# Expert results as 80 whole rows in one scatter, and the input transposes moved into the up projection

**Profiler page.** One profiled execution on the slowest core, in us unless ns is written; L12 is line 12 of the kernel. 1 busy time (PEld: TensorE's weight loads), 2 busy tenths in 40 slices (PEclk: granted clock), 3 DMA queues, 4 the chain that ended last, 5 costly groups with the idle time before them and its releaser, 6 DMA issues.

```text
span 1343.9 us, 26217 instructions
## 1 busy us (share of the span) xinstructions
PE 1280.9 (95%) x11083; PEld 573.2 (43%) x11083; DVE 274.6 (20%) x807; ACT 189.3 (14%) x411; POOL 160.3 (12%) x193
## 2 busy tenths in 40 slices
PE   6999959999999999999999999999999999999993
PEld 5774433444444444444444443444343343434431
DVE  6265261111111111111111111111111111111111
ACT  6052111010101010101010101010010101010102
POOL 2100000111111111111111111101011111111110
PEclk9999978999999999999999999999999999999996
DMA  8112538999999999999999999999999999999984
GB/s 262 60 64 90 194 127 306 388 387 387 386 386 386 388 386 387 388 389 389 388 388 389 390 389 390 386 386 386 384 378 386 386 383 379 388 386 383 388 321 139
DMA packets 129633, 454.98 MB, mean 339 GB/s; under 512 B 8503, under 2 KB 16056, under 8 KB 129614
## 3 DMA queue, kind: packets, MB, share of 16 engines
q1 hardware_dynamic: 117006, 430.60, 82.8%
q0 software_dynamic: 12608, 24.12, 8.1%
HBM read 434.83 MB, written 19.87 MB: 338 GB/s over the span
## 4 chain that ended last, share of the span: by engine, by line
PE 76%; DMA 18%; DVE 2%; SPq 2%; ACT 1%; issue 1%; POOLq 0%; POOL 0%; DVEq 0%; ACTq 0%
PE bank L1232 39%; PE bank L1241 20%; DMA ring<-in_w_gate 17%; PE bank L1152 4%; PE bank L996 4%; PE bank L1064 2%; PE bank L1016 2%; SPq L353 1%; PE bank L1023 1%; PE bank L1213 1%; PE bank L1196 1%; PE bank L1089 0%; DVE ring L718 0%; PE bank L1100 0%; DMA sums<-y_both,to_row 0%
## 5 line engine op out<-in xcount | busy, mean ns | idle before, releaser
L1232 PE MATMUL bank<-ring,x_cols 128*64 128x512 f32 x2080 | 464.4, 598 | 9.4 <-DMA ring<-in_w_gate 9.4
L1232 PEld LDWEIGHTS bank<-ring,x_cols 128*64 128x64 f32 x2080 | 143.2, 137 | 289.9 <-issue 268.1
L1241 PE MATMUL bank<-ring,x_cols 128*32 128x256 f32 x4160 | 237.9, 380 | 0.0
L1232 PE MATMUL bank<-ring,act_cols 128*64 128x512 f32 x1024 | 226.8, 595 | 0.0
L1241 PEld LDWEIGHTS bank<-ring,x_cols 128*32 128x32 f32 x4160 | 128.5, 110 | 89.8 <-issue 11.0
L517 POOL TENSOR_TENSOR pace<-steps 1x1 f32<-1x1 f32 x67 | 13.9, 208 | 1098.7 <-ACT y_both L666 793.4
L921 DVE TENSOR_REDUCE token_f<-bank 128x2 f32<-128x4 f32 x34 | 5.5, 163 | 668.6 <-PE bank L1196 668.6
L1232 PEld LDWEIGHTS bank<-ring,act_cols 128*64 128x64 f32 x1024 | 70.7, 137 | 141.1 <-issue 139.8
L1241 PE MATMUL bank<-ring,act_cols 128*32 128x256 f32 x2048 | 117.1, 380 | 0.0
L658 ACT ACTIVATE act_cols<-bank 128x512 f32<-128x512 f32 x32 | 19.1, 597 | 519.3 <-PE bank L996 519.3
L1241 PEld LDWEIGHTS bank<-ring,act_cols 128*32 128x32 f32 x2048 | 63.3, 110 | 64.4 <-issue 26.0
(11 more groups left out here) (200 smaller groups left out, 707.0 us busy)
## 6 DMA issues: line engine op xcount, KB each, us to landing
ring<-in_w_gate SPq DMA_DIRECT2D x66, 2048.0 KB, 19.5
ring<-in_w_up SPq DMA_DIRECT2D x64, 2048.0 KB, 17.1
ring<-in_w_down SPq DMA_DIRECT2D x64, 2048.0 KB, 25.3
ring<-in_w_in SPq DMA_DIRECT2D x2, 2048.0 KB, 17.1
ring<-in_w_out SPq DMA_DIRECT2D x2, 2048.0 KB, 8.3
bias_use<-bias_rows SPq DMA_DIRECT2D x196, 6.0 KB
hx<-in_x SPq DMA_DIRECT2D x4, 512.0 KB, 4.2
sums<-hx SPq DMA_DIRECT2D x4, 512.0 KB, 3.2
```

The lines of the kernel that those rows point to most:

```text
L1232: mm(main[MAIN * h:MAIN * (h + 1), :], cols[:, n, 0:MAIN], unit_tile(u)[:, k, h * PAIR:(h + 1) * PAIR], start=bool(ahead_of_bias) and n == ...
L1241: i = mm(side[32 * j:32 * j + 32, 0:QUARTER], cols[:, n, MAIN:PAD], unit_tile(u)[:, k, j * QUARTER:(j + 1) * QUARTER], start=False, stop=n ...
```

**Old kernel.**

| what | before |
|---|---|
| time, median of 3 | 1345.52 us |
| the profiled execution: time / span | 1345.61 / 1343.9 us |
| TensorE busy (PE) | 1280.9 us, 95% |
| VectorE / ScalarE / GpSimd busy | 274.6 / 189.3 / 160.3 us |
| DMA: bytes, mean rate | 454.98 MB, 339 GB/s |
| chain that ended last | PE 76%, DMA 18% |
| one expert, from act transposes to act transposes (714.67 to 748.72 us) | 34.05 us |

**Computes.**

```python
def expert_block(args):
    toks, e = args
    xb = h_pad[toks]
    gate = jnp.minimum(xb @ w_gate[e] + b_gate[e], SWIGLU_LIMIT)
    up = jnp.clip(xb @ w_up[e] + b_up[e], -SWIGLU_LIMIT, SWIGLU_LIMIT)
    glu = gate * jax.nn.sigmoid(SWIGLU_ALPHA * gate)
    return ((up + 1.0) * glu) @ w_down[e] + b_down[e]
...
y_buf = y_buf.reshape(P, D) * gate_buf[:, None].astype(h.dtype)
return jax.ops.segment_sum(y_buf, tok_buf, num_segments=N + 1)[:N]
```

**Patch.** The two result tiles of an expert (main halves, side quarters) become one tile of 80 rows and 1024 columns. ScalarE fills it with two copies of 64 rows and four of 16 rows, where it made two copies of 128 partitions. GpSimd then adds the 80 rows to the sums with one indirect DMA, where it used one for 128 half rows and one for 128 quarter rows; the row numbers need no factor 2 or 4 any more. On TensorE the transposes of the next expert's input move from ahead of up to between the main and the side part of up, just ahead of the find. The setup loses the numbers of the parts, and the semaphore that counts scatters rises by 16 an expert and not by 32.

```diff
@@ -173,13 +171,11 @@
         xT_of = [x[:].rearrange("p (k n) -> p k n", k=KC) for x in x_cols]
         actT = act_cols[:].rearrange("p (k n) -> p k n", k=KC)
         g_ffn = third[0][:, 0:D]
-        y_main, y_side = ([y_both[:, o:o + PAIR + QUARTER][:, a:b] for o in (0, PAIR + QUARTER)]
-                          for a, b in ((0, PAIR), (PAIR, PAIR + QUARTER)))
+        y_rows = [y_both[:, i * D:(i + 1) * D] for i in range(2)]
         g_final = ring[2][:, 0:D]
 
         ident = sb("ident", [P, P])
         slots = sb("slots", [P, 2 * P])
-        part_of = sb("part_of", [P, 2])
         by_four = sb("by_four", [P, 6])
         ones_main, ones_side = sb("ones_main", [P, P], BF16), sb("ones_side", [P, P], BF16)
         iota_exp = sb("iota_exp", [P, NE])
...
@@ -235,12 +231,12 @@
         bias_main = bias_use[:, 0:2 * PAIR].rearrange("p (q n) -> p q n", q=2)
         bias_side = bias_use[:, 2 * PAIR:2 * PAIR + 2 * QUARTER].rearrange("p (q n) -> p q n", q=2)
         from_row = sb("from_row", [P, UNROLL], U32)
-        to_row = sb("to_row", [P, UNROLL, 2], U32)
+        to_row = sb("to_row", [P, UNROLL], U32)
         to_f = sb("to_f", [P, 2])
         token_f = sb("token_f", [P, 2])
         gate_c = sb("gate_c", [P, UNROLL, 2])
         gate_next = sb("gate_next", [P, UNROLL, 2])
-        to_next = sb("to_next", [P, UNROLL, 2], U32)
+        to_next = sb("to_next", [P, UNROLL], U32)
 
         bank = [ctx.enter_context(nc.psum_tensor(f"bank{i}", [P, 512], F32)) for i in range(8)]
 
...
@@ -537,15 +532,11 @@
                                r * (2 * NE + 2) + b * (2 * UNROLL) + (2 * j + 3))
                         A = r * NE + b * UNROLL + j
                         pool.wait_ge(y_scaled, A * 2 + 4)
-                        pool.wait_ge(sums_landed, A * 32 + FIRST_SUMS)
+                        pool.wait_ge(sums_landed, A * 16 + FIRST_SUMS)
                         pace_step(UNROLL + j).then_inc(paced, 1)
-                        g.indirect_dma_start(out=sums_halves, out_offset=bass.IndirectOffsetOnAxis(
-                                                 ap=to_row[:, j, 0:1], axis=0),
-                                             in_=y_main[j % 2], in_offset=None,
-                                             compute_op=ALU.add).then_inc(sums_landed, 16)
-                        g.indirect_dma_start(out=sums_quarters, out_offset=bass.IndirectOffsetOnAxis(
-                                                 ap=to_row[:, j, 1:2], axis=0),
-                                             in_=y_side[j % 2], in_offset=None,
+                        g.indirect_dma_start(out=sums, out_offset=bass.IndirectOffsetOnAxis(
+                                                 ap=to_row[0:CAP, j:j + 1], axis=0),
+                                             in_=y_rows[j % 2], in_offset=None,
                                              compute_op=ALU.add).then_inc(sums_landed, 16)
 
 
...
@@ -661,10 +652,17 @@
 
                         act.wait_ge(unit_done, T + 6)
                         act.wait_ge(cells_moved, A + 1)
-                        act.wait_ge(sums_landed, A * 32 + FIRST_SUMS - 32)
-                        s.activation(y_main[j % 2], bank[4][:], ACT.Copy, scale=gate_c[:, j, 0:1]).then_inc(y_scaled, 1)
-                        s.activation(y_side[j % 2], bank[5][:, 0:QUARTER], ACT.Copy, scale=gate_c[:, j, 1:2]
-                                     ).then_inc(y_scaled, 1)
+                        act.wait_ge(sums_landed, A * 16 + FIRST_SUMS - 16)
+                        for h in range(2):
+                            half = slice(MAIN * h, MAIN * (h + 1))
+                            i = s.activation(y_rows[j % 2][0:MAIN, h * PAIR:(h + 1) * PAIR], bank[4][half, :], ACT.Copy,
+                                             scale=gate_c[half, j, 0:1])
+                        i.then_inc(y_scaled, 1)
+                        for q in range(4):
+                            quarter = slice(32 * q, 32 * q + SIDE)
+                            i = s.activation(y_rows[j % 2][MAIN:CAP, q * QUARTER:(q + 1) * QUARTER],
+                                             bank[5][quarter, 0:QUARTER], ACT.Copy, scale=gate_c[quarter, j, 1:2])
+                        i.then_inc(y_scaled, 1)
 
             act.wait_ge(unit_done, rounds * PER_ROUND)
             s.activation(mx[:, 0:1], slots[:, 0:1], ACT.Sqrt)
...
@@ -931,10 +921,9 @@
                 j = j % UNROLL
                 v.tensor_copy(from_row[0:MAIN, j:j + 1], token_f[0:MAIN, 0:1])
                 v.tensor_copy(from_row[MAIN:CAP, j:j + 1], token_f[MAIN:CAP, 1:2])
-                v.scalar_tensor_tensor(out=to_next[:, j, 0:1], in0=token_f[:, 0:1], scalar=2.0, in1=to_f[:, 0:1],
-                                       op0=ALU.mult, op1=ALU.add)
-                v.scalar_tensor_tensor(out=to_next[:, j, 1:2], in0=token_f[:, 1:2], scalar=4.0, in1=to_f[:, 1:2],
-                                       op0=ALU.mult, op1=ALU.add).then_inc(place_set, 1)
+                v.tensor_tensor(to_next[0:MAIN, j:j + 1], token_f[0:MAIN, 0:1], to_f[0:MAIN, 0:1], ALU.add)
+                v.tensor_tensor(to_next[MAIN:CAP, j:j + 1], token_f[MAIN:CAP, 1:2], to_f[MAIN:CAP, 1:2], ALU.add
+                                ).then_inc(place_set, 1)
 
             dve.wait_ge(normed_stored, 16 * NT)
             for q in range(2):
...
@@ -965,10 +954,10 @@
 
                         mark(b * UNROLL + (j + AHEAD))
 
-                        dve.wait_ge(sums_landed, A * 32 + FIRST_SUMS - 32)
+                        dve.wait_ge(sums_landed, A * 16 + FIRST_SUMS - 16)
                         dve.wait_ge(place_set, r * NEP + b * UNROLL + (j + 1))
                         v.tensor_copy(gate_c[:, j, :], gate_next[:, j, :])
-                        v.tensor_copy(to_row[:, j, :], to_next[:, j, :]).then_inc(cells_moved, 1)
+                        v.tensor_copy(to_row[0:CAP, j:j + 1], to_next[0:CAP, j:j + 1]).then_inc(cells_moved, 1)
                         dve.wait_ge(cells_moved, A + 1)
                         places(j + AHEAD, r * NEP + b * UNROLL + (j + AHEAD))
                         places_end(j + AHEAD, r * (NEP + 1) + b * UNROLL + (j + AHEAD + 2))
...
@@ -1270,9 +1259,8 @@
                                     i = tr(bank[6 + h][:, k * P:(k + 1) * P], act_of[h][:, k * P:(k + 1) * P])
                                 i.then_inc(act_T, 1)
 
-                        x_transpose(j + 1, r * per_round + b * (UNROLL // 2) + (j + 1) // 2, I)
-
                         def find_next():
+                            x_transpose(j + 1, r * per_round + b * (UNROLL // 2) + (j + 1) // 2, I)
                             pe.wait_ge(y_scaled, A * 2 + 2)
                             find(I)
 
```

More of the change, by code:

```diff
@@ L95, in build @@
         sums = nc.dram_tensor("sums", (SEQ + PAD, D), F32).ap()
-        sums_halves = sums.rearrange("t (h n) -> (t h) n", h=2)
-        sums_quarters = sums.rearrange("t (j n) -> (t j) n", j=4)
         bias_rows = nc.dram_tensor("bias_rows", (NE + 1, 3, 3, D), BF16).ap()
@@ L144, in build @@
         x_cols.append(sb("x_cols1", [P, KC * PAD]))
-        y_both = sb("y_both", [P, 2 * (PAIR + QUARTER)])
+        y_both = sb("y_both", [CAP, 2 * D])
         gate_parts = sb("gate_parts", [P, NT, 3 * NEP], BF16)
         hot = sb("hot", [P, NT, 2 * P], BF16)
-        left = KC * SEQ - KC * PAD - 2 * (PAIR + QUARTER) - NT * (3 * NEP + 2 * P) // 2
+        left = KC * SEQ - KC * PAD - 2 * D - NT * (3 * NEP + 2 * P) // 2
         assert left >= 0
@@ L447, in _ @@
             sp.wait_ge(y_scaled, rounds * (2 * NE) + 2)
-            sp.wait_ge(sums_landed, rounds * (32 * NE) + FIRST_SUMS)
+            sp.wait_ge(sums_landed, rounds * (16 * NE) + FIRST_SUMS)
             sr = sums[0:SEQ, :].rearrange("(t p) d -> p t d", p=P)
@@ L478, in _ @@
             g.iota(steps[:], pattern=[[CAP, ROUNDS]], base=0, channel_multiplier=0, allow_small_or_imprecise_dtypes=True)
-            g.iota(empty[:, 0:1], pattern=[[1, 1]], base=2 * SEQ, channel_multiplier=2, allow_small_or_imprecise_dtypes=True)
-            g.iota(empty[:, 1:2], pattern=[[1, 1]], base=4 * (SEQ + MAIN), channel_multiplier=4,
-                   allow_small_or_imprecise_dtypes=True)
+            g.iota(empty[:], pattern=[[0, 2]], base=SEQ, channel_multiplier=1, allow_small_or_imprecise_dtypes=True)
+            g.iota(filled[:], pattern=[[0, 2]], base=-SEQ, channel_multiplier=-1, allow_small_or_imprecise_dtypes=True)
             g.memset(place_in[:], 1.0).then_inc(consts_set, 1)
@@ L846, in _ @@
             v.memset(slots[:, P:2 * P].rearrange("p (j n) -> p j n", j=4)[:, :, SIDE:32], FAR)
[L847 to L854, removed]
             dve.wait_ge(g_ffn_in, 16)
@@ L945, in _ @@
                 dve.wait_ge(ranks_moved, r * (NEP + 1) + 1)
-                dve.wait_ge(sums_landed, r * (32 * NE) + FIRST_SUMS)
+                dve.wait_ge(sums_landed, r * (16 * NE) + FIRST_SUMS)
                 for j in range(AHEAD):
```

**Estimate beforehand.** The prediction took TensorE and the DMA engines as both limiting. From 1345.5 us it subtracted 7 for gate-weight waits and 1.6 for the moved transposes, giving 1336.9, say 1337 us, 8 in 10 between 1331 and 1343.5.

**After the run.** The kernel now needs 0.83% less time.

The changed kernel took 1335.42 us, the median of four runs (1332.18 to 1335.8), beside 1345.23 us of the kernel before (1344.31 to 1346.47). The ratio is 0.9917, 95% interval 0.9905 to 0.993. The span of the profiled execution fell from 1343.9 to 1333.6 us, by 10.3 us.

A forecast was written before the change was run, and what follows sets the result against it.

The forecast's parts named there:

- Two limits: From 400 us on, TensorE (busy 296 to 300 of 300 us) and the DMA engines (share 1.03) both bound the kernel.
- The sign that I gave for a slower outcome: Whole 4 KB accumulating rows load some DMA engines unevenly, holding weights behind them; doubled gate waits give 1355 us; slower 0.12.
- How much ends the waits: After 700 us DMA falls short of TensorE by 0.47 us an expert; saving that already ends the gate-weight waits.
- Bytes or pieces: Scatter's DMA saving: 0.16 us an expert if only the 64 KB count, up to 1.6 if all the excess goes.
- the software queue's excess of 1.45 us an expert: Software queue takes 29.4 us, against 16.7 at the hardware queue's rate; the 12.7 us excess put down to small accumulating pieces.
- 7 us for waits of 9.4: TensorE's waits for gate weights: 7 of the 9.4 us over the kernel counted as saved.
- 0.05 us an expert for the moved transposes: On TensorE, one change fewer between the transposes' shape and the experts' shapes saves 0.05 us an expert, 1.6 us.
- Behind the last expert: ScalarE's six copies cost nothing except here, about 1.5 us, where one GpSimd issue of 1.56 us goes.

**Why the prediction was right in its time and wrong in a step.**

The prediction was 1337 us (1331 to 1343.5), and 1335.42 was measured, 0.9917 of before (0.9905 to 0.993).

**Main cause.** The time fell because one scatter of 80 whole rows needs less time of the DMA engines for each expert than 128 half rows and 128 quarter rows, so that the weights no longer came late. The busy share of the software queue, which carries the gathers and scatters, fell between 300 and 1300 us from 9.6% to 8.0%, an estimated 0.54 us an expert. With the scatter changed alone the kernel took 1338.42 us (0.9941 of before, 0.9922 to 0.9961) and TensorE never waited for weights; with the transposes moved alone it took 1345.78 us (0.9993, 0.9983 to 1.0003) and TensorE waited 12.6 us for gate weights instead of 9.4. Without the scatter, the faster TensorE only runs into the weights sooner; with it, the same move is worth about 3 us.

**Two limits: right.** I read from the DMA share of 1.03 beside a TensorE that was busy for 296 to 300 of 300 us that both are at their limit. The runs bear that out: once the waits had begun, an expert took 34.81 us on average in the kernel before and 34.78 with the transposes moved alone, whether TensorE by itself needs 34.05 or 33.95. The Trainium skill, *DMA: Bandwidth & Descriptors*, section "Issuing engines are not separate DMA queues", says that DMAs of different issuers run and interleave on the same 16 DMA engines; the traces agree, since a lighter scatter of GpSimd ended the 9.4 us of waits for weights that SyncE had issued. The sign that I gave for a slower outcome, whole rows that load the DMA engines unevenly and double the gate waits, did not come.

**How much ends the waits: wrong.** The step said that DMA falls short by 0.47 us an expert after 700 us and that saving this ends the waits. From the first long expert on the shortfall was 34.81 - 34.05 = 0.76 us. The 0.47 was too small for two reasons. The window from 700 to 1000 us began while the weights still had a lead, that is, landed before they were needed. And idle time of TensorE does not show the whole loss: from 1000 to 1300 us, with waits throughout, 4.32 us of it are 0.50 us an expert, while the nine experts from 991.68 to 1304.97 us took 34.81 us each. The estimated 0.54 us doesn't cover 0.76, and DMA is not faster than TensorE now. The gate loads of the changed kernel still land later and later, 11.4 us after their issue at the start and 21.8 at the end, 10.4 us over 29 experts or 0.36 us an expert; before it was 12.2 to 22.5 us over about 15 experts, 0.70 each, and at 22.5 us the waits began. So the slower growth makes the ring's lead of about 10 us last for all 32 experts instead of about 17. The growth is a sign of the shortfall and not its size: the hardware queue moved 110.96 MB between 700 and 1000 us, where six loads of 2048 KB and six of 6 KB in every 33.95 us would need 111.5, which makes 0.17 us an expert. A copy of 2 MB sent once behind the first gate loads set the landing times back by 4 to 5 us; they did not recover (20.8 against 16.7 us between 740 and 840 us), and the waits returned from 1021 us on. More load brought them forward likewise: with 96 rows of 4 KB (the old 384 KB) the first long expert ended at 887 us, with the old scatter and the faster TensorE at 717.

**Bytes or pieces: mis-sized on both sides.** I priced the 64 KB saved at 0.16 us, by the rate of the weights, and put the software queue's excess of 1.45 us an expert down to small pieces. With 96 whole rows, so the old bytes in large pieces, the kernel took 1344.54 us, and the share of the queue was 8.9% instead of 8.0%: 64 KB in 16 more rows cost an estimated 0.31 us. From there to the old 256 pieces it is 0.7%, 0.24 us, and the period of the late experts says about the same: 34.57 us with 96 whole rows, 34.78 with the old pieces and the same order on TensorE. Sent as 320 quarter rows, the new 320 KB left the queue at 9.1%, and the late experts took 34.50 us: less than with 64 KB more in large pieces, although the share is the higher one. So the split between bytes and pieces is known roughly. And most of the excess stayed: in the changed kernel 5.90 MB between 700 and 1000 us take 8.0%, 24.0 us, where the weights' rate would give 15.1, still 1.0 us an expert too much. The Trainium skill, *Perfetto Trace Analysis*, section "DMA Optimizations", says that DMAs under 2 KB carry a considerable overhead each and that larger ones move better; the traces agree in direction, by the 0.24 us for 160 fewer pieces, and here the bytes weighed more.

**The terms of the sum.** I took off 7 us for waits of 9.4 that the trace names; all went, and by the experts' periods they were worth 11.4, because TensorE loses a little more than the named wait each time (16 main matmuls behind a wait take 3.65 us, and 3.51, half of 7.02, without one). I took 0.05 us an expert for the moved transposes, without a measured row; it was 0.10, the find having gone from 0.29 to 0.18 us. The Trainium skill, *TensorEngine Tiling (Array Packing)*, section "Key Properties", says that a change of the tiling mode drains TensorE; that fits a find which is shorter behind full-width transposes, and no run here separates the drain from other costs. Behind the last expert I let the longer copies, 1.5 us, be paid by one GpSimd issue less. The copies added 2.25 us (1.26 to 3.51 us from TensorE's end to GpSimd's turn) and the scatter gave back 0.94 (6.79 to 5.85 us from there to the landing), so 1.3 us were lost. That the sum came out within 2 us is in part luck: waits and pace gave 5.8 us more than I counted, and 4.1 us went again, 2.6 ahead of the experts, which no run explains, and 1.5 behind the last one.

**What to carry to other kernels.**

When two engines are both at their limit, look at the time from issue to landing over the whole kernel and not only at waits: if it grows, the transfers are too slow, and the waits start when the lead is used up. Measure a shortfall by the period of the loop from the first wait on: a window that reaches into the time before averages the lead in, and idle time misses a part. A saving on one of two limits that are close together buys little until the other one moves as well, so test the parts of a change one by one and together.

**What the runs showed of the hardware that was not expected.**

- A ScalarE copy took the same time for few partitions as for many: 64x512 took 684 ns and 128x512 688; 16x256 took 465 ns and 128x256 467. Six copies instead of two made ScalarE busy for 77 us more, none of it on TensorE's path inside the loop.
- By the busy share of its queue, an accumulating scatter is dearer than its bytes at the weights' rate even with 4 KB rows: 16 rows (64 KB) more cost 0.31 us of the DMA engines, against 0.16 at 0.39 MB/us.
- A lead that was lost at a place where TensorE then had to wait (9.2 us in one wait, with a 4 MB copy ahead of the loop) was fully back afterwards: the gate loads landed 11.1 us after their issue again. Where TensorE did not have to wait, with a 2 MB copy behind the first gate loads, a lead that was 4 to 5 us shorter was still 4.1 us shorter at 740 to 840 us, and waits came from 1021 us on.
